# A ring of gathered expert rows with eight places in place of ten

**Trace summary.** How to read it: one execution, slowest core, us unless ns; L and a number is a source line. 1 busy time by engine, 2 the same in 40 slices (tenths; PEclk the granted TensorE clock), 3 DMA queues, 4 the chain that set the end, 5 groups by cost and what they waited for, 6 DMA issues and landing times. The chain is left out here.

```text
span 3495.5 us, 33212 instructions
## 1 busy us (share of the span) xinstructions
PE 2227.8 (64%) x11771; PEld 1232.1 (35%) x11771; DVE 1753.0 (50%) x4053; ACT 675.9 (19%) x1897; POOL 1047.3 (30%) x985
## 2 busy tenths in 40 slices
PE   7949494866855555766658566575666665555565
PEld 3427383753732212232432223422343342222222
DVE  1133534322538785365345774376435347755555
ACT  0022121220111112151111331111222111211111
POOL 0013130310034444333233243232212235444442
PEclk9979696987988877978789777897778788777877
DMA  5220104023569999999989879898977989999998
GB/s 177 84 108 2 73 1 100 1 48 119 168 267 420 388 420 370 422 363 398 390 310 422 326 304 407 314 400 357 371 300 302 365 296 420 392 415 420 420 420 337
DMA packets 212291, 1015.36 MB, mean 290 GB/s; under 512 B 36128, under 2 KB 78544, under 8 KB 109728
## 3 DMA queue, kind: packets, MB, share of 16 engines
q0 software_dynamic: 117024, 825.84, 59.0%
q1 hardware_dynamic: 95104, 187.39, 15.1%
HBM read 987.99 MB, written 18.91 MB: 288 GB/s over the span
## 5 line engine op out<-in xcount | busy, mean ns | idle before, releaser
L1352 PE MATMUL fl_acc<-fl_pairs,fl_diag 128*64 128x512 f32 x3072 | 1052.5, 773 | 761.1 <-ACT fl_diag L1320 756.4
L1376 POOL DMA_INDIRECT fl_pairs<-in_peer_uv,fl_row_at x768 | 871.0, 1134 | 1559.9 <-PE fl_acc L1352 1428.1
L1299 DVE CUSTOM_DVE_ANT_0 fl_pairs<-fl_pairs,fl_rows 128x1024 f32<-128x1024 f32 x768 | 925.3, 1222 | 477.2 <-DMA fl_pairs<-in_peer_uv,fl_row_at 476.7
L1352 PEld LDWEIGHTS fl_acc<-fl_pairs,fl_diag 128*64 128x64 f32 x3072 | 415.1, 166 | 1305.4 <-issue 1222.8
L1328 ACT ACTIVATE fl_acts<-fl_dots 128x2 f32<-128x2 f32 x384 | 78.2, 204 | 1123.8 <-DVE fl_dots L1299 1118.0
L1320 ACT ACTIVATE fl_diag<-constants_sb,fl_mix 128x64 f32<-128x64 f32 x768 | 224.6, 341 | 340.6 <-DVE fl_mix L1289 333.7
L1289 DVE TENSOR_TENSOR fl_mix<-fl_row_gate,fl_acts 128x2 f32<-128x2 f32 x384 | 59.1, 155 | 282.8 <-ACT fl_acts L1328 206.7
L1741 PE MATMUL aacc<-aw_ring,at_xT 128*128 128x512 f32 x288 | 142.6, 619 | 53.3 <-DMA aw_ring<-in_w_kv 38.7
L1452 PE MATMUL pbank_late<-at_yT,wq_late 128*128 128x128 f32 x768 | 114.8, 319 | 46.0 <-DMA wq_late<-in_peer_w_query 46.0
L1452 PEld LDWEIGHTS pbank_late<-at_yT,wq_late 128*128 128x128 f32 x768 | 109.7, 231 | 65.4 <-DMA wq_late<-in_peer_w_query 53.2
L284 PE MATMUL acc<-w_ring,mixed 128*128 128x512 f32 x288 | 125.9, 599 | 10.0 <-issue 9.1
(11 more groups left out here) (383 smaller groups left out, 2735.5 us busy)
## 6 DMA issues: line engine op xcount, KB each, us to landing
aw_ring<-in_w_kv SPq DMA_DIRECT2D x48, 512.0 KB
wq_late<-in_peer_w_query SPq DMA_DIRECT2D x24, 1024.0 KB
fl_pairs<-in_peer_w_query SPq DMA_DIRECT2D x16, 1024.0 KB
cache_k<-in_past_k SPq DMA_DIRECT2D x16, 1024.0 KB
cache_v<-in_past_v SPq DMA_DIRECT2D x16, 1024.0 KB
w_ring<-in_rwkv_w_rkv SPq DMA_DIRECT2D x24, 512.0 KB, 3.2
fl_pairs<-in_peer_uv,fl_row_at POOLq DMA_INDIRECT x768
aw_ring<-in_diff_w_q SPq DMA_DIRECT2D x24, 512.0 KB
```

The source lines that it names most:

```text
L1299: dve.tensor_tensor_reduce(pair, pair, self.rows[:, u % 2, j, :], 1.0, 0.0, ALU.mult, ALU.add, self.dots[:, u % 2, q, j:j + 1]).then_inc(* ...
L1352: mm = pe.matmul(self.acc[j * FOLD:(j + 1) * FOLD, half, :], self.diag[:, self.summed % self.DIAGS, j, :], self.ring[:, g % self.RING, D + ...
L1376: pool.indirect_dma_start(self.ring[:, self.gathered % self.RING, :], None, self.io["peer_uv"], bass.IndirectOffsetOnAxis(ap=self.row_at[: ...
```

**Starting point.**

- median of 3 runs: 3507.36 us (3506.82 to 3523.82)
- the profiled execution: 3497.25 us, span 3495.5 us
- granted TensorE clock, mean: 0.821
- PE, DVE, ACT, POOL busy: 2227.8, 1753.0, 675.9, 1047.3 us
- moved by DMA: 1015.36 MB, of it 825.84 MB by GpSimd's queue
- first and last gather: 995.3 and 3458.2 us

**Computes.**

```python
eidx = jnp.take_along_axis(cand_i, top_pos, axis=-1)      # n x 8 x 16
gate = jax.nn.softmax(top_s, axis=-1)
u = expert_u[eidx].astype(F32)                            # 1024 floats per expert
h = jax.nn.gelu(jnp.einsum('nhkd,nd->nhk', u, xr.astype(F32)), approximate=False)
out = jnp.einsum('nhk,nhkd->nd', gate * h, expert_v[eidx].astype(F32))
```

**Patch.** The ring has eight places and not ten. The places are 8 KB per partition each. The same constant bounds how far GpSimd gathers ahead, picks the semaphore of a gather, and says which two places the key scores of tiles 1 and 2 borrow for their weights before the flow opens (the last two of the ring).

```diff
-    RING, DIAGS = 10, 3
+    RING, DIAGS = 8, 3
```

**Effect.** New time over old: 1.0102, so slower.

With eight places the kernel took 3539.95 us (median of 7 runs, 3534.83 to 3556.29); the kernel before took 3506.82 us in the 7 runs beside it. The ratio is 1.0102, with a 95% interval of 1.0071 to 1.0133: slower by about 1%, some 33 us. The profiled execution has a span of 3538.5 us against 3495.5 us, 43 us more, at a granted clock of 0.816 against 0.821.

The account below looks back on a forecast made before the run. The prediction took the DMA engines to bound the kernel once the gathers run. Its one sized loss, 14 gaps times 2.5 us or 35 us, led to 3542 us, range 3498 to 3615 us.

Parts of the forecast that it names:

- No work removed, no gain anywhere: Whole kernel: the change removes no transfer and no instruction; it takes two gathers, 5 us of DMA work, from the queue.
- The loss in the attention and projection stages: Between 1400 and 3000 us: some 20 gaps over 10 us, about 2.5 us lost in some 14, or 35 us.
- in the saturated stretches this should cost nothing: Stretches of little but turns, DMA 0.99 to 1.01 busy: two fewer queued gathers cost 0 us.
- That four gathers in flight are enough for steady turns: Stretches of little but turns: four gathers left in flight, not six, are 10 us of transfers, more than GpSimd's gaps there.
- VectorE's wait for rows would grow: Turns that wait for landed rows, 198.9 us before, should wait longer; no size given.
- The strongest way to the other side: Foreground stages: weight and cache loads land sooner, shortening stages beyond the gathers' loss; 3480 us; chance 0.15 for faster by over 0.5%.

**Why the prediction was right.**

A turn is two gathers of 1 MB and the work on their rows; the kernel has 384, numbered from 0. Turns 0 to 66 are the opening, 66 to 262 the three attention tiles, 262 to 294 the first stage behind them, and the rest holds little but turns. I had forecast 3542 us, and the eight-place ring took 3539.95 us, 1.0% over the kernel before (ratio 1.0102, interval 1.0071 to 1.0133).

**The main cause.** The ring is a store of landed and coming rows that feeds the DMA-bound flow across the times in which TensorE frees no place. With two places less, one turn less (two gathers, 5 us of transfers) is stored, and behind each hold that outlasts the store a turn comes 2 to 10 us late. With the ten places kept in memory and only the gathers held to eight ahead, the kernel took 3540.34 us, against 3520.95 us for the kernel before in the same set (ratio 1.0059, 1.0032 to 1.0086), with the loss at the same turns. So the number ahead is the cause; its trace leaves nothing for the ring's placing in memory, though a part of some tenths of a per cent isn't excluded by the run times.

**No work removed, no gain anywhere.** This held: instructions and bytes were the same.

**The loss in the attention and projection stages.** I had put all of it there: some 20 gaps of over 10 us in GpSimd's issues between 1400 and 3000 us, 14 of them at 2.5 us each, 35 us. The mechanism was right: the trace of before has 23 such gaps there, and outside the key-score stages the turns 66 to 262 took 28.4 us longer in the trace of the eight-place ring (1228.2 us before, 1256.6 us after). Three kernels with ten gathers ahead there took 1226.5 to 1230.4 us, four with eight 1253.7 to 1260.5 us. Single events were larger and fewer than the 14 forecast (turn 107 5.8 us, 173 6.9 us, 245 6.1 us late), and part was given back, since other work in these stages sets the pace at times: from turn 248 to turn 249 it was 22.8 us before and 14.6 us after. The three key-score stages took 14.6 us less after (282.8 and 268.2 us), so the net loss of turns 66 to 262 was only 13.7 us in that trace, and 5.9 to 23.8 us in those of the other kernels that gathered eight ahead there.

**The step that failed: "in the saturated stretches this should cost nothing".** I had reasoned that four gathers in flight are 10 us of transfers, and that GpSimd's gaps there are shorter. It held for steady turns only. Turns 294 to 383 took 456.7 us after 455.8 us, and the DMA engines were 1.01 busy at 416 GB/s. The opening lost 7.7 us and the stage of turns 262 to 294 lost 12.5 us, together more than the 13.7 us net of the attention tiles. With eight ahead only in turns 0 to 69 and 294 to 384 the opening took 353.9 us in place of 343.3; the whole kernel took 3530.76 us (ratio 1.0023, 0.9998 to 1.0048), which by itself just includes no change. I had looked for GpSimd's gaps of over 10 us and took a DMA share of 0.99 over 200 us for a queue that is never short. But a hold counts by the sum of what is fed and drained in it: two VectorE holds of 8.9 and 11.8 us stood in a row, each an idle time of under 9 us for GpSimd. From the dots of turn 25 to those of turn 28 it took 23.8 us, time for some nine gathers at 2.5 us, while GpSimd issued only five. A single idle time of 13.80 us in the steady turns of the kernel before (12.20 us after), by the same rule good for up to 5 us of loss, cost under 1 us. That the sum came so near is luck: the 20 us missed here stood against 15 us by which the key-score stages happened to be shorter and 7 us by which the loss in the rest of the tiles was set too high (35 us against 28).

**That four gathers in flight are enough for steady turns.** I had counted six in flight before and four after, behind a turn that holds about four places. This held, with little to spare. As a turn's dots began between turns 300 and 380, 7.9 gathers in the mean had been issued and not yet read with ten places, 5.9 with eight and 4.0 with at most six ahead, the turn's own two included; without these two it is six, four and two. (My working was looser than the count: 5 to 7 us of holding are two to three places at 2.5 us each, and four only with the turn's own two.) Rows reached their dots 18.0 us after the issue of their gather with ten places, 13.0 us with eight and 9.3 us with six, and a turn took 5.07, 5.08 and 5.62 us. With at most six gathers ahead the whole kernel took 3723.23 us (ratio 1.0578). The very first gather, with nothing before it, took 7.6 us from issue to dot in the kernel before, so two in flight at 2.5 us each don't cover it.

**VectorE's wait for rows would grow.** It did, from 198.9 to 240.6 us between 1400 and 3000 us.

**The strongest way to the other side.** Weights were to land sooner behind fewer queued gathers. TensorE's wait for the query weights fell only from 53.2 to 48.2 us, and in the other traces it was 41.8 to 54.0 us with eight ahead in the tiles and 51.9 and 57.8 us with ten. The three key-score stages together took 282.8 us before; two further kernels with ten ahead there took 272.0 and 278.0 us, four with eight ahead 256.5 to 279.4 us, and the one with six 282.3 us. The lean to shorter stages with eight doesn't go on to six, and no run shows that it is an effect of the limit. The time did not end on this side.

**Test of the cause by its removal.** With the choice of experts spread evenly, so that no hold of 8.9 and 11.8 us stands in the opening, that part took 337.4 us with eight places and 336.0 us with ten; it had been 351.0 and 343.3 us. The difference in whole time between eight and ten places stayed at 0.8%, since the attention tiles were as before. The whole time with ten places fell to 3491.67 us (ratio 0.9965, 0.9940 to 0.9989).

This case's gathers from HBM moved 416 to 420 GB/s in steady turns. The Trainium skill, page "DMA: Bandwidth & Descriptors", section "Bandwidth", gives about 358 GB/s as the HBM limit of one core, what each gets when both cores of a pair stream, and says that this side binds transfers between HBM and SBUF; it gives 435 GB/s as the ceiling of the fabric. Here the measurement decides, and it was near the fabric's figure. Whether the neighbour core was idle no run here shows. None of the sums above rests on the page.

**What to carry to other kernels.**

Size a prefetch ring by the longest time in which the consumer frees nothing, several neighbouring holds taken together, and not by the mean share of the DMA engines or by the longest single gap of the issuing engine. Look at the burst behind a hold: if the consumer catches up at 2.7 us per turn and its last turns of the burst are barely landed, the ring has nothing to spare, and one turn's places less costs one turn's transfer per hold. Side work in passes of 2.3 us is better spread one to a turn than bunched; here this took 0.35% off the kernel with ten places, with no work left out. And cut a difference by parts before crediting it: the total of the attention tiles hid a loss of 28 us behind key-score stages that vary by more than 20 us for no reason found here.

**What the runs showed of the hardware.**

- The step from ten to eight gathers ahead cost 0.6 to 1.0%, that from eight to six some 5% more. With six, about two gathers are in flight behind a turn's own, the DMA engines moved 377 GB/s in steady turns in place of 416, and a turn took 5.62 us in place of 5.08. That two in flight don't cover one gather's own time (7.6 us from issue to dot for the first one) is the likely reason; no run separates it.
- The same key-score stage took anything from 83 to 97 us from one kernel's trace to another's, without a shown tie to the ring, and the first dot of kernels with the same program up to there came at 1002.8 to 1010.9 us. Single traces of this kernel can't show differences below some 10 us by their spans, but turn by turn they agree to 0.1 us over long stretches.
